# A rewritten issue order for the opening part of a fused encoder trunk, with zero products, x copies and latent reads placed anew

## The edit

EARLY is written anew: the same events in another order. The two broadcasts `gb0`, `gb1` and `load0` now come first; `sq3` stands ahead of `lat0`; `lat5`, `v00`, `v01`, `qa01` come ahead of the first `ga`; `pg01` comes behind all of group 0's `ga` and `ga11`, and `pg00` behind `wf`; `lat8` is parted from `lat7` by scores, values and `pi10`. HOT has other units with other counts (54 zero products before, 54 after). XT_DVE gives the PSUM copies of x blocks 0, 1, 3, 4, 5 to VectorE, where it had 0, 1, 2, 4. RAW_PS goes from 7 to 1: for blocks 1 to 6 ScalarE now first copies the latent out of its bank to `lraw`, and the squares and VectorE's `cn` read it from there.

```diff
--- before.py
+++ after.py
@@ -32,8 +32,8 @@
 
 ON_PE = ("gb", "xtr", "lat", "ctr", "wa", "qa", "qr", "qt", "v", "ga", "wf", "pim", "pi", "pg", "ot", "op", "lot", "lop")
 XT_DMA = 7
-XT_DVE = (0, 1, 2, 4)
-RAW_PS = 7
+XT_DVE = (0, 1, 3, 4, 5)
+RAW_PS = 1
 QT_DMA = 3
 AHEAD = 2
 
@@ -50,19 +50,20 @@
     "fin1": 0.99, "yl0": 0.9199, "yl1": 0.9899}
 
 EARLY = """
-    sq0 sq1 gb2 xs0 gb0 load1 rot1 xs1 gb1 rot0 sq2 xtr0 lat0 xtr1 xs2 load0 load2 cn0 sq3 lat1 xtr2 ctr0 xs3
-    cn1 cn2 lat2 sq4 xtr3 xs4 ctr1 sq5 ctr2 wa0 wa1 xtr4 xs5 lat3 qr00 qa00 lat4 cn3 load3 qr01 sq6 sq7 y xtr5
-    ga00 cn4 v00 xs6 load4 ga10 xtr6 sq8 ga01 qt0 lat5 load6 ctr3 lat6 cn5 ctr4 qr10 qa01 xtr7 pg00 cn6 qa10
-    qr11 ctr5 ga11 v01 qa11 qt1 wf5 xtr8 wf4 wf2 wf7 wf0 wf1 wf3 qr20 ctr6 wf6 pg01 xs7 xs8 v10 ot0 pim pi00
-    sc000 qr21 pi01 sc001 win00 sc010 qt2 win01 pv000 sc011 v11 sc100 qa20 pv001 sq9 v20 sc101 ao00 lat7 lat8
-    pi10 mean00 pv010 sc102 v21 win02 xtr9 win03 pm00 sc103 pv011 ctr7 mean01 cn7 cn8 xtr10 pi11 ao01 qr30 load5
-    pm01 ctr8 sc110 pv100 sq10 v30 pv101 pg10 win10 pg11 xs9 sc111 win11 qr31 win12 pv102 qa30 qa21 ao10 pv103
-    op000 op001 op010 v31 xs10 sc112 ssq0 mean10 win13 pm10 pv110 op011 qt3 ssq1 yl2 fin0 ot1 yl3 fin1 mean11 sc113 pm11
-    pv111 qa31"""
+    load0 gb0 gb1 xs0 gb2 sq0 xtr0 xs1 sq1 sq2 sq3 rot0 lat0 xs2 xtr1 rot1 cn0 load1 load2 lat1 wa1 xtr2 xs3 sq4
+    wa0 sq5 cn1 ctr0 xtr3 lat2 xs4 xs5 ctr1 cn2 lat3 xtr4 v00 cn3 xtr5 qr00 ctr2 qa01 sq6 v01 qr01 load3 cn4 y
+    lat4 lat5 qa00 ctr3 ga01 load4 ctr4 xs6 sq7 xtr6 ga00 qr10 v10 qt0 xtr7 qa10 v11 cn5 xtr8 load6 ga11 qr11
+    sq8 lat6 pg01 ga10 cn6 xs7 ctr5 qt1 ctr6 wf6 wf4 wf3 wf1 wf7 wf0 wf2 wf5 pg00 ot0 xs8 v20 pim qr20 sc000
+    pi00 qr21 pi01 win00 sc001 sc010 qt2 win01 sc011 sc100 pv000 qa20 qa21 pv001 sq9 load5 qa11 sc101 lat7 win02
+    sc102 xtr9 pv010 ao00 win03 pv011 pi10 xtr10 mean00 ao01 mean01 sc103 lat8 pi11 cn7 pm00 sc110 pm01 pv100
+    win10 win11 pv101 ctr7 v21 cn8 pg10 pg11 win12 win13 ctr8 sc111 pv102 pv103 sq10 qr30 sc112 xs9 op000 ao10
+    qr31 op001 op010 op011 pv110 xs10 ssq0 v30 qa31 mean10 ot1 sc113 pm10 mean11 ssq1 pm11 qa30 yl2 pv111 fin0
+    fin1 yl3 v31 qt3"""
 
 HOT = {
-    ("xtr", 0): 8, ("lat", 1): 4, ("wa", 0): 2, ("ctr", 1): 6, ("lat", 5): 2, ("xtr", 1): 2,
-    ("ga", 0, 0): 4, ("v", 0, 0): 2, ("qr", 1, 0): 2, ("lat", 4): 2, ("lat", 0): 8, ("xtr", 5): 2, ("xtr", 3): 10}
+    ('lat', 0): 3, ('lat', 6): 6, ('wa', 1): 1, ('lat', 1): 2, ('xtr', 1): 11, ('ctr', 1): 2, ('xtr', 4): 3,
+    ('xtr', 3): 5, ('xtr', 6): 4, ('wa', 0): 1, ('ctr', 0): 2, ('lat', 3): 1, ('ga', 1, 1): 4, ('wf', 6): 2,
+    ('ctr', 4): 1, ('v', 0, 1): 2, ('ctr', 3): 3, ('ctr', 6): 1}
 
 
 def event_of(name):
```

## What the kernel has to compute

```python
h = concat([meta (16 tokens), x (2048 tokens)])              # L = 2064, D = 1024
u = rmsnorm(h, norm_g) @ w_in      # -> pool_in 512, pool_gate 512, c_q 256, c_kv 128, k_r 64, attn_gate 512
# mixer A: 4 channel groups, trailing windows 2/4/8/16
mean = trailing_window_sum(pool_in, w) / min(count, w)
pool_out = silu(pool_gate) * (einsum(mean - pool_in, pool_w) * pool_scale)
# mixer B: latent attention, 4 heads, chunk mask of 64 tokens
q  = rmsnorm(c_q,  q_norm_g)  @ w_q_b     # 128 plain + 64 rotary columns a head
kv = rmsnorm(c_kv, kv_norm_g) @ w_kv_b    # k_nope, v
attn_out = silu(attn_gate) * softmax_chunk_masked((q . k + rope(q) . rope(k_r)) * 192**-0.5) @ v
out = rmsnorm(h + concat([pool_out, attn_out]) @ w_out, final_norm_g)[16:]
```

## The kernel as it stood

| | |
|---|---|
| median of 3 runs | 334.74 us (333.84 to 336.04) |
| profiled execution | 332.62 us, span 331.1 us on the slowest core |
| spans of the cores | 324.6 to 331.1 us |
| TensorE (matmul) busy | 306.6 us, 93% |
| VectorE / ScalarE / GpSimd busy | 200.5 / 208.3 / 60.6 us |
| ScalarE, one 128x512 pass out of PSUM | 596 ns |
| VectorE / ScalarE, copy of one transposed x block out of PSUM | 0.69 / 1.02 us |
| DMA moved | 39.07 MB, mean 118 GB/s |

### Its profile

How to read it: one execution, slowest core, us unless ns; L and a number is a source line. 1 busy time by engine, 2 the same in 40 slices (tenths; PEclk the granted TensorE clock), 3 DMA queues, 4 the chain that set the end, 5 groups by cost and what they waited for, 6 DMA issues and landing times.

```text
span 331.1 us, 7952 instructions; the slowest of 8 cores (324.6 to 331.1 us)
## 1 busy us (share of the span) xinstructions
PE 306.6 (93%) x2321; PEld 195.8 (59%) x2361; DVE 200.5 (61%) x450; ACT 208.3 (63%) x440; POOL 60.6 (18%) x128
## 2 busy tenths in 40 slices
PE   6789797988899999999999999999999999999990
PEld 2246355856746655765676656755667656755650
DVE  0359615786868798558855787165832565055735
ACT  3347475696925876586758766676757647665624
POOL 4284451013203120022002200020000000000002
PEclk9999999999999999999999999999999999999996
DMA  7979999596919884890286017600175004400113
GB/s 136 202 188 151 241 138 173 114 211 205 174 34 195 212 184 117 163 238 16 37 187 171 3 33 161 158 2 3 32 206 146 2 1 116 110 0 3 64 65 127
DMA packets 34667, 39.07 MB, mean 118 GB/s; under 512 B 24993, under 2 KB 26673, under 8 KB 34626
## 3 DMA queue, kind: packets, MB, share of 16 engines
q1 hardware_dynamic: 32034, 31.09, 38.0%
q0 software_dynamic: 2448, 6.95, 14.4%
q10 hardware_dynamic: 144, 0.52, 0.5%
HBM read 31.34 MB, written 8.39 MB: 120 GB/s over the span
## 4 chain that ended last, share of the span: by engine, by line
PE 71%; DMA 17%; issue 3%; POOL 3%; DVE 2%; ACT 1%; SPq 1%; DVEq 0%; POOLq 0%; ACTq 0%
PE bank L652 17%; PE bank L568 14%; PE bank L593 14%; PE bank L674 8%; PE bank L540 7%; DMA wag<-w_ag 5%; DMA wpiT<-w_piT 4%; PE bank L475 4%; DMA xt<-x 4%; DMA wo<-w_o 3%; PE bank L615 2%; DMA xnT<-xs 1%; PE bank L504 1%; PE bank L682 1%; PE bank L513 1%
## 5 line engine op out<-in xcount | busy, mean ns | idle before, releaser
L801 ACT ACTIVATE pTb<-bank 128x512 bf16<-128x512 f32 x128 | 74.6, 596 | 24.5 <-PE bank L652 20.9
L652 PE MATMUL bank<-qr,keys 128*128 128x512 bf16 (+1 forms) x159 | 54.2, 357 | 1.3 <-issue 0.2
L674 PEld LDWEIGHTS bank<-Vaug,pTb 128*128 128x128 bf16 x512 | 38.5, 98 | 23.0 <-issue 0.9
L674 PE MATMUL bank<-Vaug,pTb 128*128 128x129 bf16 x512 | 48.4, 220 | 0.1
L1092 POOL TENSOR_SCALAR stat<-stat 128x1 f32<-128x1 f32 (+1 forms) x31 | 9.8, 315 | 206.5 <-DVE junk L1070 136.2
L652 PE MATMUL bank<-qa,keys 128*128 128x512 bf16 (+1 forms) x137 | 45.8, 353 | 0.1
L1032 DVE TENSOR_TENSOR y<-bank,y 128x512 f32<-128x512 f32 x28 | 19.2, 687 | 24.2 <-PE bank L593 24.2
L540 PE MATMUL bank<-wag,xnT 128*128 128x512 bf16 x125 | 29.6, 379 | 1.8 <-DMA wag<-w_ag 1.7
L568 PE MATMUL bank<-xnT,wpg 128*128 128x256 bf16 x256 | 29.4, 273 | 1.2 <-DMA wpg<-w_pg 1.2
L568 PE MATMUL bank<-xnT,wpi 128*128 128x256 bf16 x256 | 30.1, 273 | 0.0
L475 PE MATMUL bank<-wlat,xnT 128*128 128x448 bf16 x128 | 26.6, 352 | 3.2 <-DMA xnT<-xs 2.8
(11 more groups left out here) (133 smaller groups left out, 494.6 us busy)
## 6 DMA issues: line engine op xcount, KB each, us to landing
xt<-x SPq DMA_DIRECT2D x15, 512.0 KB, 6.5
y<-x SPq DMA_DIRECT2D x14, 512.0 KB, 4.5
out<-y SPq DMA_DIRECT2D x14, 512.0 KB, 5.3
wo<-w_o POOLq DMA_DIRECT2D x4, 512.0 KB, 10.4
rot<-rot_t SPq DMA_DIRECT2D x8, 128.0 KB, 5.8
wag<-w_ag POOLq DMA_DIRECT2D x2, 512.0 KB, 13.3
wpg<-w_pg POOLq DMA_DIRECT2D x2, 512.0 KB, 12.1
wpiT<-w_piT POOLq DMA_DIRECT2D x2, 512.0 KB, 13.1
```

Source lines behind the costliest of these rows:

```text
L652: ins = e.matmul(s_bank(st)[:, cols], lhsT=keys[:, half, which], rhs=of(q), start=(half == 0 and k == 0), stop=(half == 1), skip_group_che ...
L674: ins = e.matmul(o_ap(p, hp, h, i, 0, 129), lhsT=pt[:, 256 * h + 128 * i:256 * h + 128 * i + 128], rhs=Vaug[:, m, 2 * hp + h, 0:129], star ...
L801: e.activation(out=pt[:, :], in_=s[:, 0:512], func=AF.Exp, scale=SCALE).then_inc(s_ex, 1)
```

## On the chip

The edit cost 0.97% of the run time.

The changed kernel took 337.04 us (334.77 to 338.81, 12 runs) against 333.85 us (330.94 to 336.04, 12 runs) for the kernel before: ratio 1.0097, 95% interval [1.0066, 1.0128]. It is slower by 1%. The profiled execution of the changed kernel took 336.83 us, its longest core 335.3 us.

A forecast was written before the change was run, and what follows sets the result against it. It held that only TensorE's idle time could move, in the first 100 us, where TensorE alternates between full and waiting for transfers. Sum: -2.5 -0.8 +1.5 = about -1.8 us on 334.74, so 333.0 us, range 329.0 to 337.2.

The forecast's parts named there:

- The wait of lat8: TensorE's 3.2 us wait at lat8 for the transposed x, cut by scores, values and pi10 standing ahead: -2.5 us.
- The waits for weights: TensorE's 2.3 us wait for w_pg goes, but wf still meets w_piT's landing; 0.5 to 1 us survives: -0.8 us.
- The slower start: Opening on TensorE and ScalarE: first latents probably at low rate and w_ag issued later, together +1.5 us.
- half-rate products at the start: TensorE's first latents, with no zero products ahead of the first transpose, probably run at the low rate; no separate size.
- eleven zero products behind them: On TensorE ahead of xtr1, the second transpose: they delay the x pipeline by about 2 us.
- the square of block 3 ahead of block 0's: On ScalarE, ahead of lat0's squares: w_ag goes out some 2 us later.
- the raw copies: Six new latent copies, up to 0.6 us each, lengthen each chain from lat to ctr.
- a later issue of w_ag: w_ag, issued at 21.02 us before, goes out some 2 us later; its wait may grow from 1.1 to 2 or 3.
- The strongest way to the other side: The early part loses 5 us and wins 2.5, giving 337.3 us; slower by over 1% was given 0.14.
- Its main step: In the 337.3 us case: the weights, issued behind later latents, all land 3 us later.
- Its other step: In the 337.3 us case: the extra copies on ScalarE add a wait or two for ctr.

## Review

### Why the prediction was wrong

The prediction said 333.0 us, a gain of 1.8 us. The kernel got slower by 1.0% (337.04 us against 333.85): a loss of 3.2 us, inside the stated range of 329.0 to 337.2 but of the wrong sign.

**Main cause.** The new order slows the first chain that everything else hangs on: block 0 and block 1 through transpose, latent, square, root, normalising, to the first absorbed query (qa, one of TensorE's early units, which starts at 35.6 us on average against 31.4). It does so in three places that hide one another. First, nothing fills TensorE between the gain broadcasts and the first transpose, so it idles 4.3 us, runs at half rate (8 projections in 3.16 us on core 6, against 1.67 for the next block's), and has 11 zero products ahead of the second transpose: block 1's latent starts 3.0 us late on average. Second, ScalarE must square x block 3 before it may square block 0's latent, and block 3 lands at about 19 us: that square comes 3.3 us late. Third, ScalarE's new copy of each latent out of its bank (blocks 1 to 6) lengthens the rest of the chain by a ScalarE pass. With 8 zero products moved back to the first transpose the ratio fell from 1.0097 to 1.0063, with the copies of blocks 1 to 4 taken out alone to 1.0049, with the square of block 3 moved behind the latent alone to 1.0075. With the first two together it stayed at 1.0055, and with the moved square on top it fell to 0.9941, while TensorE's waits for the normalised latents fell from 3.5 to 0.9 us a core. So the same moved square is worth 1.1% where the other two are mended, and hardly shows (1.0075 for 1.0097, intervals that overlap) where they aren't. The zero products and the square without the copies' edit gave 1.0020; by that, across two jobs, the copies are worth some 0.8% there. In the kernel before, the same copies alone cost nothing that can be measured (1.0008), and its first eight zero products moved from the first transpose to the second cost 1.9% (1.0188, four runs). So that the three together are the loss is shown; how each of them works is read from the traces, and the copies' part is the least sure.

**The wait of lat8 (the latent projection of block 8) for the transposed x, forecast as -2.5 us.** The step was half right. Scores, values and a pi product now part lat8 from lat7, and lat8 waits no more on any core, but lat7 waits longer. The forecast went by core 1, whose 3.2 us was the longest wait of the eight; averaged over the cores of the kernel before, lat8 waited 1.6 us and lat7 0.8. In the changed kernel lat7 waits 1.6, so the whole wait for the transposed x fell from 2.4 to 1.6 us a core. It was not removed because SyncE may issue the DMA transposes of blocks 7 and 8 only once pi01 is done, and the pi products of group 0, of which pi01 is the last, moved with everything else: their first starts 4.7 us later on average (60.8 and 65.5 us). SyncE's timeline on core 6 shows both transposes behind pi01, whose products end at 70.5 us:

```profile
70.78 4.49 SPq L1223 DMA_TRANSPOSE xnT<-xs  x2
```

On three cores, 0, 4 and 6, the clock fell at that wait. Core 0's clock by stretches of 2.5 us (busy and count of TensorE, granted clock, DMA share, GB/s) shows one full stretch at half rate:

```profile
77.50:80.00 2.50, 2.50 (x8) 0.50 1.05 255
```

Work lost is one minus the clock, times 2.5 us, summed over the stretches from 75 to 85 us: 1.7 us on core 0 (clocks 0.50 and 0.81), 3.4 on core 4 (0.67, 0.50, 0.50, 0.97), 1.7 on core 6 (0.61, 0.71), or 0.85 us a core over all eight. That is all of the 0.8 us by which the wait had got shorter; these three cores had the latest starts of group 2 (103.0 to 103.7 us) and the longest spans (334.7 to 335.3).

**The waits for weights, forecast as -0.8 us net, by products of w_pg placed later.** They went altogether: the waits for w_ag, w_pg and w_piT had cost 2.5 us a core (their sums over the 8 cores, divided by 8), and afterwards no core shows one. That looks like a bigger gain than forecast, and is none. The products that fold w_piT (wf) start 4.4 us later on average (60.2 us against 55.8), with the same work ahead of them but for units of 0.4 us or so, and who comes late to a landing doesn't wait for it. That 4.4 is the 2.5 us saved and about 6.9 us lost ahead of it.

**The slower start, forecast as +1.5 us.** This is the step that failed. The prediction had named all three parts, half-rate products at the start with eleven zero products behind them, the square of block 3 ahead of block 0's, the raw copies. It priced the second as a later issue of w_ag (which did come, 23.7 us against 20.8 on average) and looked for its cost in the wait for w_ag. There was no such wait. Its cost was in the latents' chain, which the same square holds up. For the half rate and the six copies it set no price, and the two prices that it had named, about 2 us for the zero products and 1 to 2 us for w_ag, already came to more than the 1.5 us in its sum. Ahead of the folded weights about 6.9 us were lost by the reckoning above, where the sum had 1.5. With the three parts undone these products start at 55.8 us again instead of 60.2, so the three measure 4.4 us of it; the other 2.5 us stay in the new order without them.

**The strongest way to the other side.** The prediction put it at 337.3 us, close to the 337.04 measured, and that is in part luck. Its main step, all the weights landing 3 us later, cost nothing: no product waited for w_ag, w_pg or w_piT. Its other step did come: the waits for the normalised latents rose from 0.4 to 1.3 us a core, and a wait of 1.1 us for the latents' copies (keys) was new.

**The clock.** The half rate in the opening cost about 3 us on core 6: from 14.04 to 21.63 us core 6 ran 14 zero products and 8 of 448 columns, 21 products of 512 columns' worth, for which the full rate (0.22 us each) asks 4.6 us, and they took 7.6. Over all cores the full rate began at 18.4 us on average, against 13.2 in the kernel before; half of TensorE's busy time between its first transpose and that moment is 2.6 us a core, against 0.3, so an estimate of the clock's part is 2.3 us. On five of the eight cores the clock fell again at the waits for the third normalised latent (cn) and for the latents' copies (keys) around 35 us; on core 6 two latents then took 3.96 us where the pair takes 3.19 at full rate (in the kernel with all three parts undone). The second row's wait is that of the first qa:

```profile
35.16 0.38 PE L484 MATMUL bank<-ident,cn 128*128 128x128 bf16 x4 [0.85 <-DVE cn L910]
36.75 0.71 PE L505 MATMUL bank<-cqT,wabs 128*128 128x256 bf16 x4 [1.20 <-ACT keys L751]
37.25 1.06 PE L445 MATMUL bank<-hot 128*128 128x512 bf16 x2
...
38.96 3.96 PE L476 MATMUL bank<-wlat,xnT 128*128 128x448 bf16 x16
```

The Trainium skill's page "TensorE: Matmul & The Clock Gate", in its section "Part 1: The HAM clock gate", puts it as "the default state is throttled, and activity releases the throttle", with the two levels 1.2 and 2.4 GHz. This trace agrees: 448 columns took 0.39 us each at the start (15.43 to 18.52 us for eight) and 0.19 later, which is a ratio of two.

**The rest of the new order was good.** The kernel with all three parts undone keeps the new placement of the gates, of w_pg's products, of lat7 and lat8, the rest of the new HOT, and the copies of blocks 5 and 6. It is 0.6% faster than the kernel before, with group 2 starting at 94.9 us on average against 96.7. From wf to group 2 it needs 39.1 us where the kernel before needs 40.9: 1.8 us. That this equals the prediction's sum for the whole change is chance, since that sum was 3.3 us of saved waits less 1.5 us of loss. Up to wf the new order gains nothing: both kernels reach it at 55.8 us, though the kernel before waits 2.5 us for weights on the way and this one not at all.

**What stays open.** What each of the three parts costs can't be given as one number, since they don't add. Whether the new place of qa01 directly behind ctr2, the transpose of the third normalised latent, which leaves TensorE waiting 1.1 us for the latents' copies in every variant of the new order, costs anything by itself was not tried, nor was the new split of the x copies between VectorE and ScalarE. So it is open where the remaining 2.5 us ahead of the folded weights go.

### What to carry to other kernels

Where one list sets the order on every engine, check each moved event on each engine's queue: an operation that waits for a load must not stand ahead of a short one that feeds the longest chain. A transfer wait that vanishes from the profile is no gain until the unit that had waited starts earlier; compare the start times of a few landmarks before reading the waits. Costs in parallel branches of one chain hide one another, so undo them together as well as one by one: here the three parts, undone singly, gave back 0.2 to 0.5%, all three together 1.6%.

### What the runs showed of the hardware

The profile's figure for the granted clock reads 1.00 for every stretch up to 30 us on core 6 of the changed kernel, though from 14 to 20 us the products run at half their later rate. The trace's first record of the clock, on that core, is at 20.02 us: ahead of it the 1.00 stands for a missing record and not for the full rate. In the opening the rate has to be read from the distance of the matmuls' starts, and it doubles at that first record. Waits of the same kind drop the clock on some cores and not on others: core 1 of the kernel before waited 3.2 us for the transposed x and its next eight projections took 1.67 us, full rate, while core 6 of the changed kernel waited 2.0 us for it and the next eight took 2.65. Between 20 and 115 us no core of the kernel before fell below 1.00 in a stretch of 2.5 us; six of the changed kernel's eight did, and of them the three that fell at the wait for the transposed x had the longest spans.
